# Hybrid decoder layer on 8 cores: the order of weight chunks in projection phase A, and the place of the rotated keys

## The chip, the cores and the metric

One Trainium2 chip; the kernel is one program on 8 cores, which do not talk to each other. The time is device microseconds of the slowest core, as the median of several executions. Each core makes a 128-token by 1024-column piece of the output. Cores 2b and 2b+1 share token block b and take the two halves of the columns; both compute what they share.

## The reference

One layer, float32, 512 tokens, 2048 columns. Two branches of eight heads (a retention with rotated queries and keys, and a sparse attention with an indexer and a top 128 of the keys) share one normed, modulated input and one input projection; an MLP follows.

```python
mod = jax.nn.silu(c) @ w_ada + b_ada
shift1, scale1, gate1, shift2, scale2, gate2 = jnp.split(mod, N_MOD, axis=-1)
h = _modulate(_rms_norm(x, norm1_g), shift1, scale1)
rq, rk, rv, rg, dq, dk, dv, iq, ik, iw = jnp.split(h @ w_in, offs, axis=-1)
rq = _xpos_rotate(rq.reshape(B, L, RET_HEADS, HEAD_DIM), pos)
rk = _xpos_rotate(rk.reshape(B, L, RET_HEADS, HEAD_DIM), pos) * (HEAD_DIM ** -0.5)
...
mix = jnp.concatenate([y_ret, y_dsa], axis=-1) @ w_out
x = x + gate1[:, None, :] * mix
h = _modulate(_rms_norm(x, norm2_g), shift2, scale2)
return x + gate2[:, None, :] * (jnp.square(jax.nn.relu(h @ w_mlp1)) @ w_mlp2)
```

The rotation turns the even and the odd features of a head against each other: `x1*cos - x2*sin` and `x1*sin + x2*cos`, where position times frequency gives the angle.

## The kernel before, in words

**The stream.** Nearly all bytes are weights. SP (SyncE's queue) issues them as one stream of chunks (line 377), 1 MB each but for those of B1 and B4, into a ring of 8 slots, `raw`. A chunk is either two "units" of a projection's weights ("w") or 128 columns of the conditioning matrix ("ada"). Before each issue SP waits until the slot's old chunk has been read: an ada chunk by VectorE (DVE, semaphore `ada_read`), a w chunk by TensorE (PE, semaphore `used`). The order stands in `STREAM` (lines 67 to 79); `ring_plan` gives the slots.

**The phases.** The units run in this order: A (16 units, `rk`, the retention keys, one block of 128 input features each, all 512 tokens, result with features on the partitions), B1 (`dk` and the indexer's keys), B2, B3 (`rv`), B4 (`dv` and the indexer's weights), C1 to C4 (`iq`, `rq`, `rg`, `dq`, of the core's own 128 tokens), WO (the output projection), M1 and M2 (the MLP). A begins at unit 0, B1 at 16, B2 at 24, B3 at 32, B4 at 40, C1 at 48, C2 at 64, C3 at 80, C4 at 96, WO at 112, M1 at 144.

**A unit in A, B, C1, M1 and M2.** The float32 weights are split for fast matmuls: ScalarE (ACT) rounds the chunk into `w_hi` (`split_hi`, line 397 in the trace, one unit at a time, 4 units of room), DVE makes the rest `w_lo` in place (`split_lo`, line 625, one chunk of two units at a time, when ACT has both units). PE multiplies `w_hi` by both halves of `h` (the high pass, `main(u, HI)`, line 880) and `w_lo` by the high half (the low pass, line 883). For a pair of units PE runs high, high, low, low (end of the function of the tensor engine), with small jobs ("slots") between. The other phases (`whole`) take the float32 weights as they are (line 943).

**h is made in A itself.** Input block kt needs two ada chunks: 2kt gives its scale, 2kt+1 its shift (`ada_piece`, line 633: a multiply and sum on DVE). `take_gain1` (lines 638, 641, 647) then makes the gain, adds the bias to the shift, and scales the block of x; ACT adds the shift into h's high half (`h_high`, line 413), and DVE makes the low half (`h_low`, line 661). In `STREAM` four ada chunks, for two blocks, come ahead of their w chunk. ACT's order in A is h_high(u), split_hi(u); DVE's is ada, ada, gain and x, ada, h_low, ada, gain and x, then split_lo, h_low.

**Slots.** `slot(u)` of each engine holds the work hung between the units. ACT and DVE do `slot(u - 4)` when they come to unit u, ACT ahead of `split_hi(u)`, and DVE ahead of `split_lo`. The tables of unit numbers (`ROTATE_AT`, `RQ_TURN_AT`, `RET_AT`, `GATE_AT`, `YR_TURN_AT`) say where. What is touched:

- At the end of A ACT copies the eight banks into `rkT` (line 397, eight `rkT<-bank`). Two heads share two tiles of `rkT`: tile 2j holds the even features of heads 2j (partitions 0 to 63) and 2j+1 (64 to 127), and tile 2j+1 the odd ones. DVE rotates such a pair of tiles in four slots, units 17, 19, 21 and 23 (`rotate`, lines 352 to 357), in place.
- At unit 25 PE sums squares of B1's keys (line 1038), which waits for ACT's squares (`k_squared`, line 431, ACT's slot 24).
- At units 85 and on: `rq` is rotated by DVE and transposed by PE; then for each of the eight heads PE does query by key (line 1083, two products of 64 partitions for each of four token blocks, for the even and the odd features), DVE multiplies by the decay (line 720), and PE multiplies by the values (line 1091). DVE runs the top 128 (16 rounds, lines 665 and 666) in the same units, at every second unit from 76.
- At unit 106 DVE multiplies by the gates (line 766), and at unit 108 PE transposes the result for WO.

Of the kernel before, what the change touches and what calls it, by code (L numbers as in the profile page):

```python
# [20 lines left out]
ALU = mybir.AluOpType  # L21
# [190 lines left out]
def build(nc, x_all, x_own, vecs, tables, rot_own, masks_in, stream, out):  # L212
# [98 lines left out]
    x_scaled, h_hi, h_ready, h32_ready = sem("x_scaled"), sem("h_hi"), sem("h_ready"), sem("h32_ready")  # L311
# [3 lines left out]
    rk_rotated = sem("rk_rotated")  # L315
# [44 lines left out]
    with nc.Block() as block:  # L360
# [34 lines left out]
        def _(act):  # L395
# [14 lines left out]
            def h_high(kt):  # L410
                act.wait_ge(gain_ready, 2 * kt + 2)
                act.wait_ge(x_scaled, kt + 1)
                act.activation(h[:, :, HI, kt, :], x_in[:, :, LO, kt, :], ACT.Identity,  # L413
                               bias=mod[:, M_SH1 + kt:M_SH1 + kt + 1]).then_inc(h_hi, 1)

            def slot(u):
                if u == U_B1 - 1:
                    act.wait_ge(used, U_B1)
                    for f in range(HEADS):
                        copy(rkT[:, f, :], bank[:, f, :], rk_taken)  # L420
                if u == U_B2 - 1:
# [190 lines left out]
        def _(dve):  # L612
# [23 lines left out]
            def take_gain1(kt):  # L636
                dve.wait_ge(ada_read, 2 * kt + 2)
                dve.scalar_tensor_tensor(gain1[:, kt:kt + 1], mod[:, M_SC1 + kt:M_SC1 + kt + 1], bias_sc1[:, kt:kt + 1],
                                         vec[:, V_N1 + kt:V_N1 + kt + 1], ALU.add, ALU.mult).then_inc(gain_ready, 1)
                col = M_SH1 + kt  # L640
                dve.tensor_tensor(mod[:, col:col + 1], mod[:, col:col + 1], vec[:, V_BIAS + col:V_BIAS + col + 1],
                                  ALU.add).then_inc(gain_ready, 1)
                if kt == 0:
                    dve.wait_ge(rstd1_taken, 1)
                dve.wait_ge(gain_ready, 2 * kt + 1)
# [653 lines left out]
```

## Time and profile before

| What | us |
|---|---|
| median of 3 executions | 866.63 (866.6 to 878.34) |
| the profiled execution | 867.99 |
| its span, core 7, from the first to the last instruction | 866.0 |
| spans of the 8 cores | 859.2 to 866.0 |
| PE busy in the span | 784.8 (91%) |
| DVE busy | 636.4 (73%) |
| ACT busy | 367.8 (42%) |
| bytes moved | 273.07 MB, mean 315 GB/s |

The stream is busy nearly throughout: the page gives a mean busy share of the 16 DMA engines for each fortieth of the span, and most are at 9 tenths. No engine is the bound everywhere, so the question for each stretch is who waits for whom. The clock of PE is given beside each stretch as a share of full speed. Start times in the timelines are microseconds from the start of the span.

### The profile page before, as it was taken

What the parts mean: (1) busy time and instruction counts of PE and PEld (TensorE: products, weight loads), DVE (VectorE), ACT (ScalarE), POOL (GpSimd) and SP (SyncE); (2) the same over time, 40 slices, a digit from 0 to 9 for tenths busy, and PEclk for the clock granted to TensorE, in tenths of its full rate; (3) what the DMA queues carried; (4) which work ended last, traced back from release to release, by engine and by line L of the source; (5) the groups of instructions that cost most, each with busy time, mean ns of one, the idle gap of its engine ahead of it and who ended that gap; (6) DMA issues with size and microseconds to landing.
All of it is one profiled execution on the core that took longest, in us unless ns stands there. A gap on an engine that the chain in (4) does not pass through costs nothing. (4 is left out here: it accounts for less than half of the span.)

```text
span 866.0 us, 8521 instructions; the slowest of 8 cores (859.2 to 866.0 us)
## 1 busy us (share of the span) xinstructions
PE 784.8 (91%) x3272; PEld 583.1 (67%) x3272; DVE 636.4 (73%) x634; ACT 367.8 (42%) x494; POOL 16.1 (2%) x12
## 2 busy tenths in 40 slices
PE   3488888899999999898899999979999999999997
PEld 2366667688888897334565466457877777778775
DVE  4799899599877668477568543377788888778776
ACT  5112212422222136221020343157877878876664
POOL 0100000000100000000011100000000000000000
PEclk8588777788999999999799999989999999999999
DMA  8999999979999899999986979969999999999994
GB/s 258 345 327 339 345 344 321 315 246 299 302 305 305 271 325 345 343 349 333 340 310 247 313 272 334 305 241 297 344 348 347 328 344 347 343 326 339 346 349 178
DMA packets 40168, 273.07 MB, mean 315 GB/s; under 512 B 4288, under 2 KB 4672, under 8 KB 8256
## 3 DMA queue, kind: packets, MB, share of 16 engines
q1 hardware_dynamic: 40128, 272.53, 92.7%
q8 instruction: 26, 0.43, 0.2%
q14 instruction: 14, 0.11, 0.1%
HBM read 271.99 MB, written 0.52 MB: 315 GB/s over the span
## 5 line engine op out<-in xcount | busy, mean ns | idle before, releaser
L625 DVE TENSOR_TENSOR w_lo<-raw,w_hi 128x2048 fp32r<-128x2048 f32 (+2 forms) x128 | 284.7, 2243 | 83.4 <-ACT w_hi L397 81.3
L397 ACT ACTIVATE w_hi<-raw 128x1024 fp32r<-128x1024 f32 (+2 forms) x256 | 254.2, 1037 | 158.2 <-PE bank L880 96.7
L633 DVE CUSTOM_DVE_ANT_0 raw<-raw,c_rows 128x2048 f32<-128x2048 f32 x88 | 200.6, 2288 | 59.1 <-DMA raw<-stream 59.0
L880 PE MATMUL bank<-h,w_hi 128*128 128x512 f32 x352 | 104.0, 460 | 26.7 <-DVE h L661 19.0
L880 PEld LDWEIGHTS bank<-h,w_hi 128*128 128x128 f32 x352 | 80.2, 231 | 49.2 <-DVE h L661 28.7
L880 PE MATMUL bank<-w_hi,h_hi_t 128*128 128x512 f32 x256 | 100.8, 394 | 0.5 <-issue 0.5
L880 PE MATMUL bank<-w_hi,h_lo_t 128*128 128x512 f32 x256 | 99.7, 389 | 0.0
L880 PE MATMUL bank<-w_hi,h 128*128 128x512 f32 (+1 forms) x448 | 93.5, 364 | 0.1
L943 PE MATMUL bank<-raw,h 128*128 128x512 f32 x192 | 92.1, 621 | 0.0
L880 PEld LDWEIGHTS bank<-w_hi,h 128*128 128x128 f32 x448 | 76.8, 191 | 13.3 <-issue 0.5
L883 PE MATMUL bank<-w_lo,h_hi_t 128*128 128x512 f32 x256 | 69.4, 393 | 7.0 <-DVE w_lo L625 7.0
L943 PEld LDWEIGHTS bank<-raw,h 128*128 128x128 f32 x192 | 35.3, 195 | 40.9 <-issue 39.9
L883 PEld LDWEIGHTS bank<-w_lo,h_hi_t 128*128 128x128 f32 x256 | 47.4, 188 | 19.9 <-DVE w_lo L625 10.4
L880 PEld LDWEIGHTS bank<-w_hi,h_hi_t 128*128 128x128 f32 x256 | 48.2, 188 | 10.7 <-issue 0.8
L880 PEld LDWEIGHTS bank<-w_hi,h_lo_t 128*128 128x128 f32 x256 | 48.2, 188 | 9.7
L880 PE MATMUL bank<-w_hi,mid_hi_t 128*128 128x512 f32 x128 | 50.0, 391 | 0.0
L880 PE MATMUL bank<-w_hi,mid_lo_t 128*128 128x512 f32 x128 | 49.9, 390 | 0.0
L883 PE MATMUL bank<-w_lo,h 128*128 128x512 f32 (+1 forms) x224 | 47.5, 360 | 1.4 <-DVE w_lo L625 1.4
L883 PE MATMUL bank<-h,w_lo 128*128 128x512 f32 x176 | 48.2, 432 | 0.0
L413 ACT ACTIVATE h<-x_in,mod 128x512 fp32r<-128x512 f32 x16 | 11.6, 724 | 86.1 <-DVE x_in L647 86.1
L883 PEld LDWEIGHTS bank<-h,w_lo 128*128 128x128 f32 x176 | 38.3, 217 | 7.8
L883 PEld LDWEIGHTS bank<-w_lo,h 128*128 128x128 f32 x224 | 37.9, 188 | 8.4 <-DVE w_lo L625 2.3
(145 smaller groups left out, 664.1 us busy)
## 6 DMA issues: line engine op xcount, KB each, us to landing
raw<-stream SPq DMA_DIRECT2D x248, 1024.0 KB, 12.0
x_in<-x_all SPq DMA_DIRECT2D x4, 1024.0 KB, 12.4
raw<-stream SPq DMA_DIRECT2D x4, 768.0 KB, 6.7
raw<-stream SPq DMA_DIRECT2D x4, 544.0 KB, 7.3
piece<-x_own SPq DMA_DIRECT2D x1, 1024.0 KB, 9.3
rot_all<-tables SPq DMA_DIRECT2D x1, 512.0 KB, 14.4
piece_more<-masks_in SPq DMA_DIRECT2D x1, 512.0 KB, 7.9
out<-out_t SPq DMA_DIRECT2D x2, 256.0 KB, 2.0
```

Of the source, the lines that this page charges most:

```text
L397: act.activation(dst, src, ACT.Copy, **kw).then_inc(done, 1)
L413: act.activation(h[:, :, HI, kt, :], x_in[:, :, LO, kt, :], ACT.Identity, bias=mod[:, M_SH1 + kt:M_SH1 + kt + 1]).then_inc(h_hi, 1)
L625: dve.tensor_tensor(out_, in_, high, ALU.subtract).then_inc(lo_done, 1)
L633: dve.tensor_tensor_reduce(raw[:, slot_, :], raw[:, slot_, :], c_rows[:], 1.0, 0.0, ALU.mult, ALU.add, mod[:, ADA_COLS[i]:ADA_COLS[i] + 1] ...
L880: last = pe.matmul(dst, a, b, start=start and n == 0, stop=False)
L883: return pe.matmul(dst, a, b, start=False, stop=stop)
L943: last = pe.matmul(bank[:, b, :], x, raw[:, slot_, first + 512 * i:first + 512 * i + 512], start=start, stop=stop)
```

## The change

Four things:

1. In A each w chunk comes ahead of its four ada chunks (the first one behind the first two). DVE does split_lo at the head of a pair, and gains and shifts apart: the gain and the scaled x after an even ada chunk, the shift (`take_shift1`, its own semaphore) after the odd one. ACT splits both units first, and then makes both h_high. PE runs high, low of one unit, then high, low of the next.
2. The rotated keys: DVE's rotation writes its two results to `scr`, and ACT copies them into `rkT` in four copies of 64 partitions, so that each head lies in one tile, 128 partitions. Query by key is then one product of 128 partitions for each token block. The columns of `rq`'s weights are put in the order that fits.
3. `ROTATE_AT` is 17, 20, 23, 27 in place of 17, 19, 21, 23.
4. `RQ_TURN_AT` goes from 85 to 87, `RET_AT` from 87 to 88, `GATE_AT` with it from 106 to 107, `YR_TURN_AT` from 108 to 110.

```diff
 for kt_ in range(KT):
+    if kt_ % 2 == 0 and kt_:
+        STREAM.append(("w", kt_))
     STREAM += [("ada", 2 * kt_), ("ada", 2 * kt_ + 1)]
-    if kt_ % 2:
-        STREAM.append(("w", kt_ - 1))
+    if kt_ == 0:
+        STREAM.append(("w", 0))
...
-RQ_TURN_AT = U_C3 + 5
-RET_AT = U_C3 + 7
+RQ_TURN_AT = U_C3 + 7
+RET_AT = U_C3 + 8
 GATE_AT = RET_AT + 2 * HEADS + 3
-YR_TURN_AT = GATE_AT + 2
+YR_TURN_AT = GATE_AT + 3
-ROTATE_AT = [U_B1 + 1 + 2 * j_ for j_ in range(4)]
+ROTATE_AT = [U_B1 + 1, U_B1 + 4, U_B1 + 7, U_B2 + 3]
...
             def h_high(kt):
-                act.wait_ge(gain_ready, 2 * kt + 2)
                 act.wait_ge(x_scaled, kt + 1)
+                act.wait_ge(shift_ready, kt + 1)
...
+                if u in ROTATE_AT:
+                    j = ROTATE_AT.index(u)
+                    act.wait_ge(rk_rotated, j + 1)
+                    for e in range(2):
+                        for half_ in range(2):
+                            act.activation(rkT[64 * half_:64 * half_ + 64, 2 * j + e, :], scr[64 * e:64 * e + 64, half_, :],
+                                           ACT.Copy).then_inc(rk_placed, 1)
...
             for u in range(U_END):
-                if u < U_B1:
-                    h_high(u)
                 if u >= SPLIT:
                     slot(u - SPLIT)
+                if u == 0:
+                    h_high(0)
                 if not whole(u):
                     split_hi(u)
+                if u < U_B1 and u % 2:
+                    if u > 1:
+                        h_high(u - 1)
+                    h_high(u)
...
             def take_gain1(kt):
-                dve.wait_ge(ada_read, 2 * kt + 2)
+                dve.wait_ge(ada_read, 2 * kt + 1)
...
-                col = M_SH1 + kt
-                dve.tensor_tensor(mod[:, col:col + 1], mod[:, col:col + 1], vec[:, V_BIAS + col:V_BIAS + col + 1],
-                                  ALU.add).then_inc(gain_ready, 1)
...
+            def take_shift1(kt):
+                col = M_SH1 + kt
+                dve.wait_ge(ada_read, 2 * kt + 2)
+                dve.tensor_tensor(mod[:, col:col + 1], mod[:, col:col + 1], vec[:, V_BIAS + col:V_BIAS + col + 1],
+                                  ALU.add).then_inc(shift_ready, 1)
...
+                    need(dve, rk_placed, 4 * j)
+                    own.step(dve.tensor_tensor(scr[:, 0, :], x2_, sin, ALU.mult))
+                    own.link(dve.tensor_tensor(scr[:, 1, :], x1, sin, ALU.mult))
+                    own.step(dve.tensor_tensor(x1, x1, cos, ALU.mult))
+                    own.link(dve.tensor_tensor(x2_, x2_, cos, ALU.mult))
+                    own.link(dve.tensor_tensor(scr[:, 0, :], x1, scr[:, 0, :], ALU.subtract))
+                    dve.tensor_tensor(scr[:, 1, :], x2_, scr[:, 1, :], ALU.add).then_inc(rk_rotated, 1)
...
                     if i < EARLY:
+                        if i % 4 == 2 and i > 2:
+                            h_low(i // 2 - 1)
                         if i % 2:
+                            take_shift1(i // 2)
+                        else:
                             take_gain1(i // 2)
-                        elif i % 4 == 2:
-                            h_low(i // 2 - 1)
+                        if i in (1, EARLY - 1):
+                            h_low(i // 2)
...
-                    if u < U_B1:
-                        h_low(u + 1)
+                    if 0 < u < U_B1:
+                        h_low(u - 1)
...
                         for b in range(NB):
-                            for e in range(2):
-                                f = 2 * j + e
-                                last = pe.matmul(bank[:, INNER_B, P * b:P * b + P], rkT[part, f, P * b:P * b + P],
-                                                 rqT[f // 4][part, P * (f % 4):P * (f % 4) + P], start=e == 0, stop=e == 1)
+                            last = pe.matmul(bank[:, INNER_B, P * b:P * b + P], rkT[:, hd, P * b:P * b + P],
+                                             rqT[hd // 4][:, P * (hd % 4):P * (hd % 4) + P], start=True, stop=True)
...
+                if u < U_B1:
+                    for v in (u, u + 1):
+                        main(v, HI)
+                        main(v, LO)
+                        slot(v)
+                    continue
```

DVE in A, one pair of units, before. `w_lo` is split_lo, `h` is h_low, the wide ISA row is an ada chunk and the 128x1 one its sum, `gain` and `mod` the gain and the shift, `x_in` the scaled block of x.

```order
L625 TENSOR_TENSOR w_lo<-raw,w_hi 128x2048
L661 SCALAR_TENSOR_TENSOR h<-x_in,mod,h 128x4x128
L633 ISA raw,mod<-raw,c_rows 128x2048
L633 ISA mod 128x1
L633 ISA raw,mod<-raw,c_rows 128x2048
L633 ISA mod 128x1
L638 SCALAR_TENSOR_TENSOR gain_81<-mod,bias_sc_84,vec 128x1
L641 TENSOR_TENSOR mod<-mod,vec 128x1
L647 SCALAR_TENSOR_TENSOR x_in<-x_in,gain_81,rstd_61 128x4x128
```

DVE in A, one pair of units, in the changed kernel (its line numbers are its own).

```order
L638 TENSOR_TENSOR w_lo<-raw,w_hi 128x2048
L677 SCALAR_TENSOR_TENSOR h<-x_in,mod,h 128x4x128
L646 ISA raw,mod<-raw,c_rows 128x2048
L646 ISA mod 128x1
L651 SCALAR_TENSOR_TENSOR gain_81<-mod,bias_sc_84,vec 128x1
L657 SCALAR_TENSOR_TENSOR x_in<-x_in,gain_81,rstd_61 128x4x128
L646 ISA raw,mod<-raw,c_rows 128x2048
L646 ISA mod 128x1
L662 TENSOR_TENSOR mod<-mod,vec 128x1
```

The gain and the scaled x have moved ahead of the second ada chunk, and the shift stands alone behind it.

ACT from the last pair of A to B2, before. `h` is h_high, `w_hi` is split_hi (768 wide in B1), `rkT<-bank` the copies at A's end, `dkT<-bank` those at B1's end, `t_62` the squares for which PE waits at unit 25.

```order
L413 ACTIVATE h<-x_in,mod 128x4x128
L397 ACTIVATE w_hi<-raw 128x1024
L397 ACTIVATE w_hi<-raw 128x768 x3
L397 ACTIVATE rkT<-bank 128x512 x8
L397 ACTIVATE w_hi<-raw 128x768 x5
L397 ACTIVATE w_hi<-raw 128x1024 x3
L397 ACTIVATE dkT<-bank 128x512 x3
L397 ACTIVATE w_hi<-raw 128x1024
L431 ACTIVATE t_62<-dkT 128x512 x3
```

The same stretch of ACT in the changed kernel, where `rkT<-scr` are the placing copies.

```order
L415 ACTIVATE h<-x_in,mod 128x4x128 x2
L399 ACTIVATE w_hi<-raw 128x768 x3
L399 ACTIVATE rkT<-bank 128x512 x8
L399 ACTIVATE w_hi<-raw 128x768 x2
L428 ACTIVATE rkT<-scr 64x512 x4
L399 ACTIVATE w_hi<-raw 128x768 x3
L428 ACTIVATE rkT<-scr 64x512 x4
L399 ACTIVATE w_hi<-raw 128x1024 x3
L428 ACTIVATE rkT<-scr 64x512 x4
L399 ACTIVATE dkT<-bank 128x512 x3
L399 ACTIVATE w_hi<-raw 128x1024
L440 ACTIVATE t_62<-dkT 128x512 x3
```

Three groups of four placing copies now stand between B1's and B2's `w_hi`, the second ahead of B2's first `w_hi` and the third ahead of the squares. A fourth follows later in B2.

## Rows read from the trace of the kernel before

**Rows 1.** Stretches of core 7: busy time of each engine, granted clock, DMA share.

```profile
core 7: us, PE busy (x) PEld busy (x) DVE busy (x) ACT busy (x) POOL busy (x), PEclk, DMA share, GB/s
60.00:80.00 20.00, 18.10 (x63) 14.23 (x64) 18.13 (x20) 3.45 (x4) 0.00 (x0) 0.76 0.99 334
160.00:180.00 20.00, 19.22 (x71) 15.53 (x70) 11.75 (x10) 6.32 (x11) 0.00 (x0) 0.78 0.75 253
340.00:360.00 20.00, 20.00 (x74) 11.69 (x73) 9.19 (x6) 5.51 (x9) 0.00 (x0) 1.00 1.00 342
440.00:460.00 20.00, 20.00 (x98) 12.76 (x97) 17.26 (x28) 4.78 (x9) 2.28 (x2) 1.00 0.74 261
560.00:580.00 20.00, 13.88 (x49) 9.10 (x48) 12.24 (x25) 9.26 (x19) 0.55 (x1) 0.83 0.69 256
```

**Rows 2.** Timeline of DVE, phase A: start us, us, then the idle time before.

```profile
31.72 0.75 DVE L647 SCALAR_TENSOR_TENSOR x_in<-x_in,gain,rstd 128x512 f32<-128x512 f32 x1 [3.35 <-ACT rstd L397]
...
56.74 2.29 DVE L625 TENSOR_TENSOR w_lo<-raw,w_hi 128x2048 fp32r<-128x2048 f32 x1 [1.79 <-ACT w_hi L397]
...
64.15 0.22 DVE L638 SCALAR_TENSOR_TENSOR gain<-mod,bias_sc,vec 128x1 f32<-128x1 f32 x1
...
64.29 0.15 DVE L641 TENSOR_TENSOR mod<-mod,vec 128x1 f32<-128x1 f32 x1
...
64.41 0.75 DVE L647 SCALAR_TENSOR_TENSOR x_in<-x_in,gain,rstd 128x512 f32<-128x512 f32 x1
...
73.09 2.29 DVE L625 TENSOR_TENSOR w_lo<-raw,w_hi 128x2048 fp32r<-128x2048 f32 x1 [1.80 <-ACT w_hi L397]
...
157.03 0.75 DVE L661 SCALAR_TENSOR_TENSOR h<-x_in,mod,h 128x512 fp32r<-128x512 f32 x1
```

**Rows 3.** Timeline of ACT, one pair of units in phase A.

```profile
120.43 0.72 ACT L413 ACTIVATE h<-x_in,mod 128x512 fp32r<-128x512 f32 x1 [4.28 <-DVE x_in L647]
121.06 1.04 ACT L397 ACTIVATE w_hi<-raw 128x1024 fp32r<-128x1024 f32 x1
```

**Rows 4.** Timeline of PE, phase A, and the start of B2.

```profile
92.45 5.80 PE L880 MATMUL bank<-h,w_hi 128*128 128x512 f32 x16 [2.30 <-DVE h L661]
...
206.51 7.56 PE L880 MATMUL bank<-w_hi,h 128*128 128x512 f32 x32
...
217.54 2.73 PE L1038 MATMUL bank<-ones,t 128*128 128x1 f32 x24
```

**Rows 5.** Timeline of ACT from the end of A to B2.

```profile
167.87 4.03 ACT L397 ACTIVATE rkT<-bank 128x512 f32<-128x512 f32 x8 [9.83 <-PE bank L883]
...
175.21 0.85 ACT L397 ACTIVATE w_hi<-raw 128x768 fp32r<-128x768 f32 x1 [1.86 <-PE bank L880]
...
190.96 1.06 ACT L397 ACTIVATE w_hi<-raw 128x1024 fp32r<-128x1024 f32 x1 [5.45 <-PE bank L880]
...
206.72 1.58 ACT L397 ACTIVATE dkT<-bank 128x512 f32<-128x512 f32 x3 [5.24 <-PE bank L883]
...
209.12 1.16 ACT L431 ACTIVATE t<-dkT 128x512 f32<-128x512 f32 x2
```

**Rows 6.** Timeline of DVE in B1.

```profile
180.96 0.69 DVE L352 TENSOR_TENSOR scr<-rkT,rot_all 128x512 f32<-128x512 f32 x1
...
185.07 1.76 DVE L625 TENSOR_TENSOR w_lo<-raw,w_hi 128x1536 fp32r<-128x1536 f32 x1
...
202.92 2.29 DVE L633 CUSTOM_DVE_ANT_0 raw<-raw,c_rows 128x2048 f32<-128x2048 f32 x1
```

**Rows 7.** Timeline of PE, the retention heads.

```profile
419.48 3.78 PE L1083 MATMUL bank<-piece,rkT 64*128 64x128 f32 x16 [3.84 <-DVE piece L720]
...
443.24 2.05 PE L1083 MATMUL bank<-piece,rkT 64*128 64x128 f32 x16
...
447.04 1.05 PE L1091 MATMUL bank<-rv,piece 128*128 128x128 f32 x8
...
480.81 1.26 PE L886 MATMUL bank<-ident,piece 128*128 128x128 f32 x8 [2.01 <-DVE piece L766]
```

More of the change, by code:

```diff
@@ L310, in build @@
     half_set, mod_taken, gain_ready = sem("half_set"), sem("mod_taken"), sem("gain_ready")
-    x_scaled, h_hi, h_ready, h32_ready = sem("x_scaled"), sem("h_hi"), sem("h_ready"), sem("h32_ready")
+    x_scaled, shift_ready, h_hi, h_ready, h32_ready = sem("x_scaled"), sem("shift_ready"), sem("h_hi"), sem("h_ready"), sem("h32_ready")
     rk_taken, b1_taken, k_squared, k_summed, kms_ready, krstd_ready, krstd_spread, k_ready = (
@@ L314, in build @@
         sem("krstd_spread"), sem("k_ready"))
-    rk_rotated = sem("rk_rotated")
+    rk_rotated, rk_placed = sem("rk_rotated"), sem("rk_placed")
     rv_taken, dv_taken = sem("rv_taken"), sem("dv_taken")
@@ L434, in slot @@
                     act.wait_ge(k_ready, 3)
-                    act.wait_ge(rk_rotated, 4)
+                    act.wait_ge(rk_placed, 16)
                     for b, at_ in enumerate((4, 5, 6, 7)):
@@ L673, in slot @@
                     j = ROTATE_AT.index(u)
+                    x1, x2_ = rkT[:, 2 * j, :], rkT[:, 2 * j + 1, :]
+                    cos, sin = rot_all[:, 0, :], rot_all[:, 1, :]
                     dve.wait_ge(rk_taken, 2 * j + 2)
                     dve.wait_ge(const_landed, 64)
-                    rotate(dve, own, rkT[:, 2 * j, :], rkT[:, 2 * j + 1, :], rot_all[:, 0, :], rot_all[:, 1, :],
-                           scr[:, 0, :], scr[:, 1, :], rk_rotated, j + 1)
+                    need(dve, rk_placed, 4 * j)
[5 more added lines that the diff above has]
+                    dve.tensor_tensor(scr[:, 1, :], x2_, scr[:, 1, :], ALU.add).then_inc(rk_rotated, 1)
                 if u == U_C1 + 1:
@@ L707, in slot @@
                         dve.wait_ge(rq_taken, i + 1)
-                        x4 = rq_nat[i].rearrange("p (j e n) -> p j e n", j=2, e=2)
-                        cos, sin = (rotq[:, s, :].unsqueeze(1).to_broadcast([P, 2, P]) for s in range(2))
-                        ta, tb = (rq_scr[:, 256 * s:256 * s + 256].rearrange("p (j n) -> p j n", j=2) for s in range(2))
+                        x4 = rq_nat[i].rearrange("p (h e n) -> p h e n", h=4, e=2)
+                        cos, sin = (rotq[:, s, 0:64].unsqueeze(1).to_broadcast([P, 4, 64]) for s in range(2))
+                        ta, tb = (rq_scr[:, 256 * s:256 * s + 256].rearrange("p (h n) -> p h n", h=4) for s in range(2))
                         rotate(dve, own, x4[:, :, 0, :], x4[:, :, 1, :], cos, sin, ta, tb, rq_rotated, i + 1)
@@ L1074, in slot @@
                     if not odd and hd < HEADS:
-                        j, part = hd // 2, slice(64 * (hd % 2), 64 * (hd % 2) + 64)
                         if hd == 0:
                             pe.wait_ge(rqT_ready, 2)
-                            pe.wait_ge(rk_rotated, 4)
+                            pe.wait_ge(rk_placed, 16)
                         need(pe, inner_ready, hd)
                         for b in range(NB):
-                            for e in range(2):
-                                f = 2 * j + e
-                                last = pe.matmul(bank[:, INNER_B, P * b:P * b + P], rkT[part, f, P * b:P * b + P],
-                                                 rqT[f // 4][part, P * (f % 4):P * (f % 4) + P], start=e == 0, stop=e == 1)
+                            last = pe.matmul(bank[:, INNER_B, P * b:P * b + P], rkT[:, hd, P * b:P * b + P],
+                                             rqT[hd // 4][:, P * (hd % 4):P * (hd % 4) + P], start=True, stop=True)
                         last.then_inc(inner_done, 1)
@@ L1237 @@
     rq, rk, rv, rg, dq, dk, dv, iq, ik, iw = (win[:, a:b] for a, b in zip([0] + cuts, cuts + [win.shape[1]]))
-    rq, rk = paired(rq), paired(rk)
+    rq = rq.reshape(D, HEADS, P // 2, 2).transpose(0, 1, 3, 2).reshape(D, HW)
+    rk = paired(rk)
     cols = lambda a: arr(a).reshape(-1, P).T
```

2 lines of the change are left out of this document (1 added, 1 removed).

## The prediction

> **What bounds the kernel now.** I read the stretches first, then the timelines of DVE, ACT and PE through A and B, and last the retention heads. The stretches [rows 1] show three regimes. In A (60 to 80 us) PE is busy 18.10 of 20 and DVE 18.13, with the stream's engines at 0.99. At A's end (160 to 180) the stream falls to 0.75: the ring is full, so the consumers set the time. At 340 to 360 it is at 1.00, the stream's own stretch. At 440 to 460 PE is busy for all 20 us and the stream has 0.74, and at 560 to 580 it has 0.69. So the stream holds slack both ahead of its own stretch (325 to 424) and behind it; its own stretch starts from chunks whose slots PE frees. A delay of PE in A or B makes the stream idle longer and arrives whole at the end, and a gain of PE at 424 to 480 uses idle time of the stream and arrives too.
>
> In A the pace is DVE's. From one split_lo to the next there are 73.09 - 56.74 = 16.35 us [rows 2], and the only idle time in it is 1.79 for ACT's second w_hi, since ACT does h_high and then that unit's split behind the last scaled x [rows 2, 3].
>
> **A, a pair of units.** In the changed order ACT must do h_high(2k-1), which waits for the last shift of the pair, and only then both splits of the next pair; DVE's next instruction is the split_lo that waits for both. The DVE bubble is then the h_high (0.63 from its start to the next, 121.06 - 120.43), one split of 1.04 and one more of about 1.0 [rows 3], 2.7 us with the hand-over, in place of 1.79: +0.95. The early w chunk does not help, because the bubble is ACT's order and not a late chunk. The shift (0.15, at 64.29) stood between the gain (0.22 from 64.15) and the x that waited for it (64.41), where it cost nothing [rows 2]. Now it stands alone, between 0.15 and 0.27; I take 0.2, twice, less 0.13 for one gain whose wait h_low hides: +0.25. A pair takes 16.35 + 1.2 = 17.55 us.
>
> **A, from first to last.** The first scaled x is at 31.72 in both, as it waits for rstd [rows 2]. Behind it come x 0.7, the ada chunk that used to be done during that wait 2.2, its shift and the two-split bubble to 37.7, split_lo 2.2, ada 2.2, gain and x 1.05, ada 2.2 and shift 0.3: 45.6. Seven pairs of 17.55 bring the last shift to 168.5 and the last h_low, behind its h_high, to 170.1. Before it ended at 157.8 [rows 2]. Part comes back at the end of A, as PE needed 167.87 - 157.8 = 10.1 us behind it (the start of the rkT copies [rows 5]): one high pass and two low ones. Now unit 14 is free at 165.2, and two units remain. A unit is 24 matmuls of 512 columns: at 7.56/32 = 0.236 us that is 5.7 us, and at 5.80/16 = 0.36, the first high pass after an idle time, 8.7 [rows 4]. I take 6.8, nearer to the first: 165.2 + 13.6 = 178.8. Term A: **+11** (bounds +9 and +15). The saving in A of PE's own waits is none, since each unit is now released singly, 8.8 us apart, and done before the next.
>
> **B1 and B2: the placing copies.** From here I count in before's clock, everything being 11 later. The keys' rotation in DVE stays at six instructions (180.96 to 185.07 [rows 6]). New are sixteen copies on ACT. The nearest row is the eight copies from banks in 4.03, 0.50 each [rows 5]; four are 2.0 to 2.5, and I take 2.1. They stand in ACT's queue ahead of splits, and wait there for DVE's rotation.
> - Unit 17: split_hi(21) was done at 176.1 [rows 5]; now it ends at 185.07 + 2.1 + 0.85 = 188.0, and DVE's split_lo for 20 and 21 waits for it, 3 us late. PE comes to that unit later, so it costs nothing there.
> - Unit 20: the rotation stands in front of split_hi(24), which was done at 192 [rows 5], while PE starts B2 at 206.51 [rows 4]. DVE gets to this rotation behind three ada chunks. The third started at 202.92 [rows 6]; without any wait for the stream it now ends at 202.6, and at 207.1 if each lands as long after its slot is free as before. The rotation 4.1, four copies 2.1 and a split 1.06 make it 209.9 to 214.4. PE stalls 3.4 to 7.9 us.
> - Unit 23: the second split of B2 1.0 and split_lo 2.2 (DVE free at 213.1 to 217.6), three ada chunks 6.6, the rotation 4.1, four copies 2.1, the dkT copies 1.5, split_hi(27) 1.0, the first square 0.6: 229.1 to 233.6. PE needed the square at 217.54 [rows 4] and it was there since about 209.7 [rows 5]. So PE's job at unit 25 starts 11.6 to 16.0 us late, first stall included.
> - Unit 27 comes some 8 us ahead of its need, and costs nothing.
>
> Term B: **+13.5** (bounds +3, if DVE has more lead than I see, and +17 with some slow matmuls after the stalls). Behind the waiting copies are ACT's splits, behind these DVE's split_lo and its ada reads, and for those reads SP waits; so the stream stands too and cannot catch up.
>
> **Retention.** Query by key of a head is 16 records in 2.05 us with 64 partitions; 8 records over 128 partitions take 1.05 [rows 7], 1.0 less a head. Head 0 lies in the stream's stretch; heads 1 to 7 give 7.0, and the first of them 0.9 more, as it ran slowly (3.78 [rows 7]). PE's wait of 2.01 for the gated product at 480.81 [rows 7] goes, as the transposes are two units later and the gate one. The wait of 3.84 ahead of head 1 stays about the same: DVE's product now stands behind a top-128 round, and PE has one unit more to do meanwhile. In all -9.9; DVE, busy 17.26 of 20 at 440 to 460 [rows 1], allows 20 - 17.26 = 2.7 in 20 us there, or 7.7 in 57 us, where it rather than PE would lead. I take **-9.5** (bounds -3 and -10). The rotation of rq works on as many elements, and its two units of delay are covered, since heads start later as well. The order of slots in the ring is new, but each wait of SP is for a read that is long past.
>
> **The sum.** 867.99 (the profiled execution: span 866.0 and 2.0 around it) + 11 + 13.5 - 9.5 = 883.0. The median shown, 866.63, lies 1.4 lower, so 881.6, or **882 us**, 1.8% slower.
>
> **The rivals.**
> - *The B2 stalls are mostly hidden.* For it: DVE loses one rotation in B1 (unit 19), and may come to unit 20 with more lead. Against: ACT's queue order puts copies ahead of the first split of B2 and ahead of the squares. B costs 3: 871.
> - *The stream sets the end, and takes up every delay* (the other side). If in A and B the stream went on filling slots while PE waits, its own stretch at 340 to 424 would begin on time, and only the retention's gain would be left: 881.6 - 24.5 = 857, 1.1% faster. It decides from the point where the stream does not idle more before 325 than it did. For it: share 1.00 at 340 to 360. Against: 0.75 at 160 to 180 [rows 1], a ring that is full already.
> - *The retention gives little.* DVE with its top-128 rounds and gates leads: -3 in place of -9.5: 888.
> - *The clock in A.* The granted clock is 0.76 at 60 to 80, a mixture of the two levels of 1.2 and 2.4 GHz [rows 1], and a high pass after a wait of 2.30 took 5.80 [rows 4]. With a wait ahead of each unit, PE could stay at the lower level: 24 x 0.472 = 11.3 us a unit against 8.8 between units, +2.5 for some 14 units: 917. The Trainium skill (TensorE: Matmul & The Clock Gate, "HAM oscillation — how this bites in real kernels") says that matmul bursts parted by waits can each start at the throttled clock; by it alone this rival would be the likeliest. The row bears out a slow start, but not one that lasts.
> - *A does get faster.* Five chunks, 5.24 MB, at 334 GB/s [rows 1] are 15.7 us, 0.65 less than a pair takes now: -5 in A, with B and the retention as forecast 866. ACT's order speaks against it.
>
> **How the numbers follow.** Forecast 0.50, with a range of its own of 875 to 889; stalls hidden 0.17; the stream takes up all 0.13; little from retention 0.12; clock 0.05; A faster 0.03. The range is 858 to 892: it leaves out the clock, the best end of the stream's case and tails. About 2% (17.3 us, below 849.3 or above 884.0) is what a measurement of this kernel can tell from no change. Over 2% slower: 0.2 of the forecast's half, 0.10 of little retention, the clock 0.05 and a little of the rest, 0.37. Over 2% faster needs the stream's case and more: 0.03. Within 2%: 0.60.
>
> **What would show it.** In the changed profile DVE's idle time before split_lo in A should be about 2.7 for each pair, with pairs 17.5 apart, and the rkT copies should start near 179. PE should wait for ACT's w_hi at the start of B2 (3 to 8 us) and for the squares at unit 25 (6 to 9). Each head should have 8 records in about 1.05, and the wait for the gated product should be gone. The stream's share should fall in A and at B2, and rise at 440 to 480. I am wrong if the rkT copies start before 172, or if B2's first two jobs come without waits, or if the shift seen at 220 us is gone by 424.

## The result, and the profile after

The changed kernel took 882.56 us as the median of 5 executions (881.25 to 901.51); the kernel before, run on the same chip beside it, 878.34 as the median of 5 (866.6 to 889.23). Of both, one die was disturbed in some executions, and the ratio leaves those out: 1.0182, 95% interval 1.0157 to 1.0206. The profiled execution took 882.56 with a span of 880.8 on core 2, 14.8 more than the 866.0 of before.

The same events in both traces (start, us) say where that came from. PE's idle time and its slow matmuls are in these differences.

| Event | before | after | later by | gained or lost since the event above |
|---|---|---|---|---|
| the rkT copies at A's end | 167.87 | 176.34 | 8.5 | +8.5 |
| first matmul of B2 | 206.51 | 224.77 | 18.3 | +9.8 |
| PE's job at unit 25 | 217.54 | 244.49 | 27.0 | +8.7 |
| C1 | 324.1 | 353.6 | 29.5 | +2.5 |
| the last C2 run ahead of the heads | 383.36 | 407.17 | 23.8 | -5.7 |
| first matmul of WO | 487.1 | 498.7 | 11.6 | -12.2 |
| M2 | 766.5 | 778.3 | 11.8 | +0.2 |
| end of PE | 860.8 | 875.4 | 14.6 | +2.8 |

The table compares the slowest core of each, 7 before and 2 after. The last line is no effect that I can give to the change: from M2 to the end the eight cores of before needed 93.5 to 97.8 us, and those of the changed kernel 93.5 to 97.2.

The stretches of the changed kernel, columns as in [rows 1]:

```profile
60.00:80.00 20.00, 16.55 (x60) 12.79 (x60) 15.95 (x20) 4.34 (x6) 0.00 (x0) 0.83 1.00 332
180.00:200.00 20.00, 20.00 (x77) 16.60 (x77) 15.25 (x15) 6.65 (x10) 0.00 (x0) 0.81 0.88 291
200.00:220.00 20.00, 15.15 (x58) 12.22 (x56) 14.85 (x17) 0.00 (x0) 0.00 (x0) 0.81 0.83 265
220.00:240.00 20.00, 14.80 (x48) 11.71 (x48) 13.80 (x15) 6.76 (x10) 0.00 (x0) 0.66 0.67 238
240.00:260.00 20.00, 15.51 (x61) 13.55 (x62) 13.48 (x12) 8.47 (x12) 4.25 (x1) 0.71 0.71 233
325.00:424.00 99.00, 97.56 (x437) 63.84 (x436) 66.58 (x61) 34.97 (x53) 0.00 (x0) 1.00 0.99 339
424.00:480.00 56.00, 46.98 (x189) 27.63 (x188) 47.22 (x84) 8.61 (x15) 5.49 (x3) 0.94 1.00 339
560.00:580.00 20.00, 16.81 (x40) 7.13 (x38) 7.46 (x9) 5.50 (x10) 0.00 (x0) 1.00 0.99 325
```

And those stretches of the kernel before that the rows ahead of the prediction don't hold:

```profile
200.00:220.00 20.00, 20.00 (x97) 16.97 (x96) 17.64 (x19) 6.10 (x9) 0.00 (x0) 0.93 0.92 292
220.00:240.00 20.00, 20.00 (x96) 16.93 (x96) 16.71 (x20) 4.23 (x5) 4.25 (x1) 0.91 0.94 299
325.00:424.00 99.00, 88.10 (x279) 46.47 (x278) 68.94 (x81) 28.75 (x43) 0.00 (x0) 0.95 1.00 342
424.00:480.00 56.00, 54.80 (x236) 33.07 (x234) 42.03 (x75) 6.38 (x11) 4.55 (x4) 0.96 0.82 290
```

Three things are to be seen. At 200 to 260 PE loses 14.5 us of busy time, and its granted clock falls to 0.66 and 0.71, between the two levels of 1.2 and 2.4 GHz. The stream falls there to 0.67 of its time: it stands with PE, as forecast. But at 325 to 480 and at 560 to 580 it is at 0.99 to 1.00, where before had 0.82 at 424 to 480 and 0.69 at 560 to 580 [rows 1]: part of what it missed it makes up where the kernel before left it room.

Half of the -5.7 in the table is a wait of the kernel before that the changed one has no more; the other half is slow matmuls around it. DVE waited 4.35 for an ada chunk from the stream, ACT for DVE's piece behind it, and PE for ACT:

```profile
362.30 2.29 DVE L633 CUSTOM_DVE_ANT_0 raw<-raw,c_rows 128x2048 f32<-128x2048 f32 x1 [4.35 <-DMA raw<-stream]
...
365.10 0.60 ACT L459 ACTIVATE piece<-bank 128x512 f32<-128x512 f32 x1 [7.00 <-DVE piece L696]
...
365.74 1.12 PE L1064 MATMUL bank<-dkT,piece 64*128 64x512 f32 x2 [2.83 <-ACT piece L459]
```

**A.** Timeline of DVE of the changed kernel; the rows answer to [rows 2].

```profile
29.95 0.75 DVE L657 SCALAR_TENSOR_TENSOR x_in<-x_in,gain,rstd 128x512 f32<-128x512 f32 x1 [3.80 <-ACT rstd L399]
...
46.54 2.29 DVE L638 TENSOR_TENSOR w_lo<-raw,w_hi 128x2048 fp32r<-128x2048 f32 x1 [2.74 <-ACT w_hi L399]
...
64.10 2.29 DVE L638 TENSOR_TENSOR w_lo<-raw,w_hi 128x2048 fp32r<-128x2048 f32 x1 [2.75 <-ACT w_hi L399]
...
167.53 0.75 DVE L677 SCALAR_TENSOR_TENSOR h<-x_in,mod,h 128x512 fp32r<-128x512 f32 x1 [0.85 <-ACT h L415]
```

The wait ahead of each split_lo is 2.75 in place of 1.79, and a pair takes 64.10 - 46.54 = 17.56. ACT's rows for the same pair show why: the row at 62.08, both splits, has no idle time ahead of it and starts as soon as the h_high of 61.45 is through, so it waited for that h_high and for no chunk.

```profile
61.45 0.72 ACT L415 ACTIVATE h<-x_in,mod 128x512 fp32r<-128x512 f32 x1 [5.47 <-DVE mod L662]
62.08 1.99 ACT L399 ACTIVATE w_hi<-raw 128x1024 fp32r<-128x1024 f32 x2
```

**B1 and B2.** Timelines of the changed kernel: PE, then ACT, then DVE. They answer to [rows 4], [rows 5] and [rows 6].

```profile
211.82 3.32 PE L910 MATMUL bank<-h,w_lo 128*128 128x512 f32 x12
224.77 10.60 PE L907 MATMUL bank<-w_hi,h 128*128 128x512 f32 x32 [9.62 <-ACT w_hi L399]
235.21 4.37 PE L910 MATMUL bank<-w_lo,h 128*128 128x512 f32 x16
244.49 5.28 PE L1065 MATMUL bank<-ones,t 128*128 128x1 f32 x24 [4.91 <-ACT t L440]
```

```profile
221.06 2.58 ACT L428 ACTIVATE rkT<-scr 64x512 f32<-64x512 f32 x4 [22.59 <-DVE scr L700]
223.66 2.95 ACT L399 ACTIVATE w_hi<-raw 128x1024 fp32r<-128x1024 f32 x3
238.65 2.59 ACT L428 ACTIVATE rkT<-scr 64x512 f32<-64x512 f32 x4 [12.03 <-DVE scr L700]
241.26 1.57 ACT L399 ACTIVATE dkT<-bank 128x512 f32<-128x512 f32 x3
```

```profile
207.02 2.29 DVE L646 CUSTOM_DVE_ANT_0 raw<-raw,c_rows 128x2048 f32<-128x2048 f32 x1 [2.14 <-DMA raw<-stream]
...
212.26 2.29 DVE L646 CUSTOM_DVE_ANT_0 raw<-raw,c_rows 128x2048 f32<-128x2048 f32 x1 [2.74 <-DMA raw<-stream]
...
216.96 0.68 DVE L695 TENSOR_TENSOR scr<-rkT,rot_all 128x512 f32<-128x512 f32 x1
```

Read backwards from PE's 224.77: it waits for the first split of B2, that one for four copies (221.06), these for the rotation (216.96 to 221.0), and that for ada chunks which reach DVE late. ACT stands idle for 22.59 us meanwhile, although the splits that stand behind the copies in its queue need nothing from the rotation. The four copies take 2.58, 0.65 each.

**The heads.** Timeline of PE of the changed kernel; the rows answer to [rows 7].

```profile
443.88 2.07 PE L1107 MATMUL bank<-piece,rkT 128*128 128x128 f32 x8 [7.21 <-DVE piece L743]
...
457.00 1.05 PE L1107 MATMUL bank<-piece,rkT 128*128 128x128 f32 x8
457.90 1.88 PE L970 MATMUL bank<-raw,h 128*128 128x512 f32 x4
459.62 1.05 PE L1115 MATMUL bank<-rv,piece 128*128 128x128 f32 x8
...
462.23 1.05 PE L1107 MATMUL bank<-piece,rkT 128*128 128x128 f32 x8
...
496.15 1.04 PE L913 MATMUL bank<-ident,piece 128*128 128x128 f32 x8
```

And two rows of the kernel before, a head's length apart:

```profile
436.74 2.05 PE L1083 MATMUL bank<-piece,rkT 64*128 64x128 f32 x16
...
443.24 2.05 PE L1083 MATMUL bank<-piece,rkT 64*128 64x128 f32 x16
```

From head to head it is 6.50 before and 462.23 - 457.00 = 5.23 after: 1.27 less, not 1.0. From start to start the products of a head give 1.08 (0.90 in place of 1.98), and each of the two groups of projection matmuls 0.1 (1.72 in place of 1.82). The gated product is no longer waited for (496.15). The wait ahead of head 1 grew from 3.84 to 7.21; e4_tables_alone has 7.54 there with the old products, so the later unit numbers made it.

### The profile page after: what moved, and what is told of

It reads as the page before. It is cut to its first block and busy times, and to the rows that moved or that the text cites. A ratio compares the mean times of both kernels' runs of the same rounds, so it can differ in the third digit from the quotient of the medians.

```text
span 880.8 us, 8402 instructions; the slowest of 8 cores (871.0 to 880.8 us)
## 1 busy us (share of the span) xinstructions
PE 779.4 (88%) x3208; PEld 578.6 (66%) x3208; DVE 637.6 (72%) x634; ACT 376.5 (43%) x510; POOL 16.1 (2%) x12
## 5 line engine op out<-in xcount | busy, mean ns | idle before, releaser
L907 PE MATMUL bank<-h,w_hi 128*128 128x512 f32 x352 | 106.6, 468 | 35.3 <-DVE h L677 28.8
L907 PE MATMUL bank<-w_hi,h 128*128 128x512 f32 (+1 forms) x448 | 96.7, 373 | 9.6 <-ACT w_hi L399 9.6
L907 PEld LDWEIGHTS bank<-w_hi,h 128*128 128x128 f32 x448 | 79.2, 197 | 23.8 <-ACT w_hi L399 10.1
L970 PE MATMUL bank<-raw,h 128*128 128x512 f32 x192 | 89.1, 604 | 0.0
L415 ACT ACTIVATE h<-x_in,mod 128x512 fp32r<-128x512 f32 x16 | 11.6, 724 | 110.8 <-DVE mod L662 110.8
```

Of the source, the lines that this page charges most:

```text
L907: last = pe.matmul(dst, a, b, start=start and n == 0, stop=False)
L970: last = pe.matmul(bank[:, b, :], x, raw[:, slot_, first + 512 * i:first + 512 * i + 512], start=start, stop=stop)
```

## The experiments

The ratio is always to the kernel before, run on the same chip in the same session. The chip of the first four gave before a median of 877.74 us, not 866.63, so their times aren't to be set beside 882.56, only their ratios. The others but e9 and e10 ran on one more chip. All event times below are of the profiled execution of each, on its slowest core unless said otherwise.

| Kernel, core | A's end | B2 | job at 25 | C1 | head 1 | WO | end of PE |
|---|---|---|---|---|---|---|---|
| before, 7 | 167.9 | 206.5 | 217.5 | 324.1 | 419.5 | 487.1 | 860.8 |
| after, 2 | 176.3 | 224.8 | 244.5 | 353.6 | 443.9 | 498.7 | 875.4 |
| e1_a_undone, 2 | 168.2 | 217.0 | 236.7 | 349.4 | 442.5 | 497.3 | 876.5 |
| e2_a_alone, 6 | 176.3 | 209.9 | 229.3 | 335.5 | 430.7 | 495.6 | 877.8 |
| e3_copies_behind, 2 | 175.0 | 208.6 | 225.0 | 333.0 | 432.1 | 487.1 | 869.8 |
| e4_tables_alone, 0 | 168.1 | 201.6 | 216.7 | 324.3 | 423.7 | 485.8 | 866.7 |
| e6_after_again, 4 | 176.4 | 225.0 | 244.7 | 354.7 | 446.2 | 501.3 | 880.6 |
| e7_splits_first, 6 | 162.3 | 216.3 | 236.0 | 346.1 | 437.9 | 492.9 | 872.0 |
| e8_both, 4 | 161.8 | 199.3 | 216.8 | 322.9 | 421.4 | 484.0 | 867.6 |
| e11_heads_again, 7 | 166.8 | 200.3 | 211.2 | 325.4 | 428.2 | 482.2 | 860.3 |
| e12_calm_again, 6 | 162.9 | 201.5 | 214.1 | 331.5 | 426.1 | 482.9 | 860.8 |

The slowest core is not the same one each time, and the granted clock of the traced cores differs: on core 4 of e8_both it was 0.81 at 424 to 480, on core 6 of e7_splits_first 0.94. So here are the same events as medians over all eight cores:

| Kernel | A's end | C1 | head 1 | WO | end of PE |
|---|---|---|---|---|---|
| before | 167.9 | 323.9 | 414.6 | 481.2 | 857.1 |
| after | 175.3 | 353.2 | 443.4 | 498.3 | 873.0 |
| e1_a_undone | 167.6 | 345.9 | 437.5 | 492.7 | 871.0 |
| e3_copies_behind | 174.8 | 332.5 | 430.6 | 485.7 | 866.2 |
| e6_after_again | 174.7 | 353.2 | 444.6 | 499.6 | 878.0 |
| e7_splits_first | 162.1 | 343.2 | 435.0 | 490.1 | 867.6 |
| e8_both | 161.6 | 322.6 | 420.4 | 475.9 | 855.5 |

**e1_a_undone**: the changed kernel with A as before (order of chunks, gain and shift, order of ACT, DVE and PE in A).

```diff
-    if kt_ % 2 == 0 and kt_:
-        STREAM.append(("w", kt_))
     STREAM += [("ada", 2 * kt_), ("ada", 2 * kt_ + 1)]
+    if kt_ % 2:
+        STREAM.append(("w", kt_ - 1))
```

> The changed kernel with phase A as it was before (order of chunks, of ScalarE, of VectorE and of TensorE in A); the placing copies, the spread rotations and the retention stay changed. The traces of before and after differ by 8.5 us at the end of A. Theory (delays of A pass whole to the end): 882.5 - 8.5 = 874 us, rkT copies from about 168, the waits of B2 as large as in the changed kernel (first w_hi about 9.6 us late, squares about 5). Rival (the stream's stretch takes delays up): less than 3 us gained, 880 or more.

Ratio 1.0061 (1.0013 to 1.0108), 886.75 us, against 1.0182 with A changed, measured in another session: 1.2%, some 10 us, come back, so the ratios speak for the theory (the delay of A passes to the end) and against the rival of less than 3 us. The slowest cores alone would say otherwise: of 8 us at A's end 4 are left at C1 and 1.4 at head 1. By the medians it is 7.7 at A's end, 7.3 at C1, 5.9 at head 1 and 2.0 at the end, and against e6_after_again 7.0 to 7.3 at all four. The wait at B2 is there without the change in A (9.95 ahead of 216.96), so A does not make it.

**e2_a_alone**: the kernel before with the change in A and nothing else.

```diff
     STREAM += [("ada", 2 * kt_), ("ada", 2 * kt_ + 1)]
-    if kt_ % 2:
-        STREAM.append(("w", kt_ - 1))
+    if kt_ == 0:
+        STREAM.append(("w", 0))
```

> The kernel before with the change of phase A alone. Theory: VectorE waits 2.75 us ahead of each split_lo of A, pairs of 17.55, A ends 8 to 9 us later, and the whole takes 866.6 + 8.5 = 875. Rival (the stream's own stretch takes up to 5.6 us back, as the two traces show for the whole change): 869.5. Second rival: A's order gains nothing and costs nothing: 866.6.

889.5 us, ratio 1.0104 with a wide interval (0.9969 to 1.0239): the time doesn't settle it. The trace does: A's end is at 176.3 as in the changed kernel. PE then reaches B2 at 209.9, without a wait, and unit 25 at 229.3, 19.4 us behind it and not 11.0 as before, though no copies stand in the way there. PE's timeline has the reason:

```profile
222.85 6.58 PE L896 MATMUL bank<-w_lo,h 128*128 128x512 f32 x16 [5.58 <-DVE w_lo L631]
```

DVE makes this w_lo at 220.51, behind a rotation (216.40) that stands behind three ada chunks with waits for the stream of 0.35, 0.96 and 1.83. So a late A alone brings a rotation into the way of B2's first split_lo.

**e3_copies_behind**: the changed kernel, with ACT's four groups of copies behind the splits of units 21, 25, 29 and 31.

```diff
+PLACE_AFTER = [21, 25, 29, 31]
...
                 if not whole(u):
                     split_hi(u)
+                if u in PLACE_AFTER:
+                    place(PLACE_AFTER.index(u))
```

> The changed kernel with ScalarE's placing copies moved behind the splits that they held up (behind the splits of units 21, 25, 29 and 31), nothing else. Theory: the copies' place in ScalarE's queue makes both waits of B2; with it gone TensorE starts B2 at once, 21 us are saved at 320 us, less the 5.6 that the stream's stretch gave back before: 882.5 - 21 + 5.6 = 867; the rest of the delay (A, 8.5) and the retention's gain (12) then stand alone, which would give 863. Rival (the rotation's own time on VectorE makes the waits): waits of more than 5 us stay at B2 and the time is 875 or more.

877.9 us, ratio 0.9975 (0.9935 to 1.0014). B2 starts at 208.6 in place of 224.8. Timeline of PE:

```profile
208.56 7.41 PE L910 MATMUL bank<-w_hi,h 128*128 128x512 f32 x32
219.66 5.53 PE L913 MATMUL bank<-w_lo,h 128*128 128x512 f32 x16 [3.69 <-DVE w_lo L641]
225.03 2.77 PE L1068 MATMUL bank<-ones,t 128*128 128x1 f32 x24
```

The wait of 9.62 is gone, and the 32 matmuls take 7.41 instead of 10.60. What is left is a wait for split_lo, since DVE still has the rotation ahead of it. So about 2% hung on where 16 small copies stand in a queue: the changed kernel's own ratio (1.0182) is from another session, but C1 comes 20.7 us sooner by the medians. Of those, 13 to 14 are left at head 1 and 7 to 12 at the end (against after and e6_after_again).

**e4_tables_alone**: the kernel before with the changed places of the rotation of rq, of the heads and of the gate.

```diff
-RQ_TURN_AT = U_C3 + 5
-RET_AT = U_C3 + 7
+RQ_TURN_AT = U_C3 + 7
+RET_AT = U_C3 + 8
...
-YR_TURN_AT = GATE_AT + 2
+YR_TURN_AT = GATE_AT + 3
```

> The kernel before with the later unit numbers alone (rq transposes at 87, heads from 88, gate at 107, transposes at 110). Theory: the wait of 2.0 us for the gated product goes, and the heads keep their 16 records in 2.05: 864.6. Rival (the later numbers are worth more, since TensorE has another unit to do while it waits for VectorE's first product): 862 or less. Rival: no change, 866.6.

873.79 us, ratio 0.9951 (0.9916 to 0.9987): 4.3 us for three numbers, without any change in the matmuls. That is nearer to the first rival (4.6 us) than to the theory (2.0), but the interval holds both.

**e5_before_again and e6_after_again**: both kernels once more.

> The kernel before, unchanged, for a trace of it on the chip of the experiments, where it took a median of 877.7 us against 866.6 in the first session. Theory: the stream moves fewer bytes a second at full share here (333 to 341 GB/s in the experiments' pages against 343 to 349), A and B keep their times (A ends at about 168, C1 begins at about 324) and the difference comes after 325, where the stream sets the pace. Rival: the PE clock is lower and all phases are longer.

> The changed kernel, unchanged, for a time and a trace on the chip of the experiments. Theory (stream takes up delays here more, since it is slower): ratio 1.010 or less, with A's end at 176, C1 at 353 and the heads at about 444, no later than with A undone (442.5). Rival (terms add up as in the first session): ratio 1.018.

The first gave 888.72 in two executions and no ratio. Its slowest core had a mean granted clock of 0.907, against 0.931 in the first trace, and does not part the theory from the rival. Cores 2 to 5, at 0.951 to 0.961, do: the median of their C1 is 323.0, as in the first trace (322.8 on its four cores with such a clock), and that of their end 862.4 against 857.2, so the difference comes behind C1, as the theory has it. The second gave 1.0252 (1.0122 to 1.0381), 897.28 us: above the 1.010 that a stream taking up every delay would give. That theory fell; it had come from the slowest cores of e1_a_undone.

**e7_splits_first**: the changed kernel, with ACT's splits of a pair ahead of the last h_high of the pair before.

```diff
                 if u < U_B1 and u % 2:
                     if u > 1:
-                        h_high(u - 1)
-                    h_high(u)
+                        h_high(u - 2)
+                    h_high(u - 1)
+                if u == U_B1 - 1:
+                    h_high(u)
```

> The changed kernel with another order of ScalarE in A alone: both splits of a pair come ahead of the last h_high of the pair before. Theory: the wait of 2.75 us ahead of each split_lo of A is ScalarE's order; without it a pair takes 14.8 us on VectorE, and the stream (5.24 MB a pair, 335 GB/s) holds it at 15.5 or so: A ends 12 to 15 us earlier than in the changed kernel (161 to 164), the heads 2 to 5 us earlier, as the stream takes up the rest. Rival (the wait is for something else, a chunk or TensorE): A's end stays at 176.

892.29 us, no ratio. The trace shows the order of ACT to be what made A slow: A's end comes at 162.3, 14 us ahead of the changed kernel in the same session and 5.6 ahead of before. At B2 only 8.7 of the 14 are left: the copies wait for the rotation as they did, and that for an ada chunk that DVE begins 8.7 us sooner and no more (206.25 against 214.99), with waits for the stream of 3.62, 0.82 and 1.38 ahead of it and its two forerunners. The 8.7 last to the end (872.0 against 880.6), through C1, the heads and WO: by the medians 10.0 at C1, 9.6, 9.5, and 10.4 at the end.

**e8_both**: e3 and e7 together.

```diff
+PLACE_AFTER = [21, 25, 29, 31]
...
+                        h_high(u - 2)
+                    h_high(u - 1)
```

> The changed kernel with both edits on ScalarE: splits first in A, and the placing copies behind the splits. Theory: A ends at 161 to 164, B2 starts without a wait, C1 begins 8 to 12 us ahead of the kernel before, and the stream, which then hardly idles before 325, sets the end: 866 to 870 here, ratio 0.988 to 0.993 against before. Rival (each gain is lost to the stream): the same as with the copies behind alone, 0.9975.

871.86 us, ratio 0.9889 (0.9819 to 0.9958), as the theory had it, but C1 comes at 322.9, 1 us and not 8 to 12 ahead of before. B2 starts at 199.3. Timeline of DVE, which waits for the stream ahead of the rotation:

```profile
196.45 2.29 DVE L651 CUSTOM_DVE_ANT_0 raw<-raw,c_rows 128x2048 f32<-128x2048 f32 x1 [3.75 <-DMA raw<-stream]
...
205.17 0.69 DVE L700 TENSOR_TENSOR scr<-rkT,rot_all 128x512 f32<-128x512 f32 x1
...
209.15 2.28 DVE L643 TENSOR_TENSOR w_lo<-raw,w_hi 128x2048 fp32r<-128x2048 f32 x1
```

PE's low pass waits 4.78 for that w_lo: the rotation at unit 20 is itself in the way of B2's first split_lo. By the medians the copies' new place gives 20.6 us at C1 against e7_splits_first, 14.6 at head 1 and 12.1 at the end.

**e9_heads_alone and e11_heads_again** (the same kernel twice): A as before, the heads as changed, and rotations and copies where neither meets B2's first units.

```diff
+ROTATE_AT = [U_B1 + 1, U_B1 + 3, U_B2 + 3, U_B2 + 5]
+PLACE_AFTER = [21, 23, 31, 33]
```

> The changed kernel with A undone, and with rotations and placing copies out of the way of B2: rotations at units 17, 19, 27 and 29, copies behind the splits of units 21, 23, 31 and 33. What is left of the change is the placement, the 128-partition products and the later unit numbers. Theory: A ends at 168, B2 and its job at unit 25 start without a wait (205 and 217, C1 at 324), as in the kernel before, and the retention gives 8 to 12 us: ratio 0.986 to 0.990 (868 against 877.7). Rival (the stream takes most of the retention's gain too, as it took A's): 0.993 to 0.996, like the later numbers alone.

> A second run of e9 (e9 gave a B2 without waits, at 205 and 217 us, but all its timed runs were of a disturbed chip). Expected as before: ratio 0.986 to 0.990; rival 0.993 to 0.996.

**e10_calm and e12_calm_again** (again one kernel): the same tables, with the new A and its splits first.

> As the one before, but with the changed order of A and both splits ahead of the last h_high. Theory: what kept B2 waiting when both edits were made is the second rotation, ahead of the split_lo of B2's first pair and behind ada chunks late from the stream; at unit 19 it is out of the way. A ends at 162, B2 starts at 199 and its job at unit 25 at 211 (217 with both edits), and the ratio is 0.978 to 0.984. Rival (the stream is the bound before 325 once A is short): C1 no earlier than the 322.9 of both edits, ratio 0.989.

> A second run of e10 for the same reason. Its trace had A's end at 160 and B2 at 198 and 211 us. Expected: ratio 0.978 to 0.984; rival 0.989, as with both edits.

e9 (900.62 us) and e10 (892.26) have no ratio; before took 904.29 beside them. Of the second pair, the heads alone came to 867.91 us, ratio 0.9885 (0.9851 to 0.992), and with the new A to 871.26 us, ratio 0.9876 (0.984 to 0.9912), against 878.68 for before. So the heads with their later unit numbers are worth about 10 us, of which e4_tables_alone gave 4.3 for the numbers alone. With the rotation out of the way PE needs 10.9 us from B2 to its job at unit 25 in e11_heads_again, as before, and 12.6 in e12_calm_again. The new A with its splits first adds nothing that can be measured, as the rival of e12_calm_again has it (0.989, not 0.978 to 0.984), though A ends 4 us sooner. The stretch 180 to 240 of e12_calm_again, first core 0 and then core 3:

```profile
180.00:240.00 60.00, 54.78 (x251) 45.88 (x250) 45.91 (x44) 17.68 (x24) 4.25 (x1) 0.94 0.99 311
...
180.00:240.00 60.00, 60.00 (x249) 50.85 (x247) 46.51 (x47) 17.81 (x24) 4.25 (x1) 0.79 0.98 307
```

The stream is at 0.98 and 0.99 in both, and at 1.00 on cores 0 and 7 of e11_heads_again: where nothing stalls PE, the stream has no slack behind A to give. Core 0 did as many matmuls as core 3, at a higher clock, and waited in between. The median over the eight cores of PE's end is 1 us sooner than in e11_heads_again (855.8 against 856.9), and on the slowest core it is 860.8 against 860.3.

## Why the prediction was right or wrong

The number, 882, is within 1 us of the median, and inside the range. It came out by terms that were wrong in opposite directions, so that it lies so close is luck. The steps that failed are term B, +13.5 with an upper bound of +17, which measured +21.0; "so the stream stands too and cannot catch up"; and the sizes of the terms of A and of the retention.

- **A, a pair of units: right.** Forecast wait 2.7 and pair 17.55; measured 2.75 and 17.56. e7_splits_first shows the cause to be ACT's order: with it turned, DVE's wait fell to 1.85, 0.71 and 1.08 in three pairs on end, and the pairs to 15.5 and 15.9. There ACT waits for the w chunk (5.19 ahead of 72.35), so the stream sets the pace, near the 15.7 of the rival "A does get faster", and A's end comes 5.6 ahead of before, where that rival had 5. It fell for the changed kernel by ACT's order, as forecast.
- **Term A: +11 forecast, +8.5 measured**, just under the lower bound of 9. The step "The first scaled x is at 31.72 in both" failed: it was at 29.95, because GpSimd's root took 1.03 and not 2.94 (last section). That is 1.8. The two last units took 6.4 each and not 6.8, 0.8 more. The stream's share fell in A as forecast, though not from the start: 1.00 at 60 to 80, 0.89 at 120 to 140, where before had 0.99.
- **The clock in A, a rival at 917, fell.** At 60 to 80 the granted clock was 0.83, and 0.76 before [rows 1], although PE waited more. Single high passes after a wait were slow (5.80 at 93.20, behind 2.56 of idle), others after one of 1.94 were not (4.49 at 110.75). The Trainium skill (TensorE: Matmul & The Clock Gate, "HAM oscillation — how this bites in real kernels") says, of a kernel with longer waits than these, that each burst behind a wait starts at the throttled clock. Here only some did.
- **Term B: +13.5 forecast, +21.0 measured** (29.5 - 8.5), outside its bounds. The places and the chain were right, both stalls among them. The sizes: 9.8 at B2 against 3.4 to 7.9, as DVE's ada chunks came later (waits for the stream of 2.14 and 2.74) and four copies took 2.6 and not 2.1; and then the matmuls behind each stall, which I had left to a word about the upper bound. The 32 of the first high pass took 10.60 in place of 7.56, the low pass 4.37 in place of 3.79, the sums at unit 25 5.28 in place of 2.73: 6.2 together. e3_copies_behind confirms both: with the copies behind the splits, the wait and the slow high pass went, and the ratio fell from about 1.02 to 0.9975. One thing the forecast's chain does not name: the second rotation on DVE also holds up B2's first split_lo by itself (3.69 in e3_copies_behind, 4.78 in e8_both, 5.58 in e2_a_alone).
- **"So the stream stands too and cannot catch up": half wrong.** It stood (0.67 at 220 to 240). But on the slowest core 5.7 came back at C1 and C2. There PE had waited for the stream before, by way of ACT and DVE: the wait of 2.83 shown with the result. From C1 to the last C2 run PE's idle time fell from 4.3 to 1.4, and its busy time by 2.9, at a granted clock of 1.00 in place of 0.97. Over the medians of the cores only 1.7 came back there: five of before's eight cores had no such stall. So a delay passes nearly whole where PE comes behind the stream (e7_splits_first against e6_after_again: 10.0 at C1, 9.6 at head 1), and a gain is cut where PE comes up with it (e3_copies_behind: 20.7 at C1, 13 to 14 at head 1, with 3.90 of the same wait at 375.68). The rival that the stream takes up every delay is no better: the delay at WO was 11.6, and e6_after_again gave 1.025.
- **Retention: -9.5 forecast, -12.2 measured**, past the bound of -10. The heads were forecast at 1.0 each and gave 1.27. "The wait of 3.84 ahead of head 1 stays about the same" was wrong: it became 7.21. For it, waits of 1.02 and 1.79 ahead of transposes before the heads went. PE's idle time in the stretch is the same in both, some 9 us; the gain is all in busy time: 1.27 for each head behind the second, and 3 from head 1 to head 2, where before's matmuls ran slowly (10.76, against 7.80 after). DVE, which by my bound might lead, took 47.22 of 56 at 424 to 480. It made all of PE's waits there (7.21, 0.20 and 1.61), but from head 1 on PE set the pace.
- **The sum.** Forecast +11 + 13.5 - 9.5 = +15.0; measured +8.5 + 21.0 - 5.7 - 12.2 + 3.0 = +14.6. Too much in A (2.5) and too little from the heads and the stream (8.4) stood against too little in B (7.5) and in the rest (3.0). By the medians over cores the terms are +7.4 + 21.9 - 1.7 - 10.5 - 1.2 = +15.9: A and B are off in the same way, the stream's part is small and the retention's nearly as forecast.

What stays open: what share of the 4.3 us of e4_tables_alone comes from which of its three numbers, and what the changed kernel would give in the session of e1 to e4, where it was not run.

## What to carry to other kernels

An engine's queue is in order, so a cheap instruction that waits for another engine costs what stands behind it, not itself: 16 copies of 0.65 us at the head of splits cost some 20 us at C1 and 7 to 12 at the end; behind the splits PE waits for none of them. Ask of each one added what it waits for, and put it behind the work that PE needs next.

Price a stall of PE with the slow matmuls behind it (here 6 us on 14.5 of idle). And before adding the terms of two stages, ask who is ahead between them, PE or the stream: a delay passed there nearly whole, and of a gain of 21 us 7 were lost. And read the medians over the cores beside the slowest core: here one stall of the slowest core before (2.83) looked like a rule for all.

## What the runs showed of the hardware

**GpSimd's root took 2.94 us or 1.03, by what VectorE did.** The same 128x4 instruction, first in the changed kernel and then in the one before:

```profile
26.12 1.03 POOL L611 TENSOR_TENSOR ms_x<-ms_x,half 128x4 f32<-128x4 f32 x1 [25.68 <-DVE ms_x L872]
```

```profile
25.98 2.94 POOL L598 TENSOR_TENSOR ms_x<-ms_x,half 128x4 f32<-128x4 f32 x1 [25.54 <-DVE ms_x L849]
```

DVE ran an ada chunk from 25.75 to 28.03 before; in the changed kernel it was idle from 26.15. Over the eight cores of all fourteen traces, 46 roots began while an ada chunk ran on DVE. They took 2.93 to 3.15 us, and each ended 0.88 to 0.90 behind the end of that chunk. The other 66 took 1.03. Two of these are of kernels with the old A, where the chunk came late from the stream. On core 4 of e1_a_undone:

```profile
25.05 1.03 POOL L605 TENSOR_TENSOR ms_x<-ms_x,half 128x4 f32<-128x4 f32 x1 [24.60 <-DVE ms_x L863]
...
25.29 2.29 DVE L640 CUSTOM_DVE_ANT_0 raw<-raw,c_rows 128x2048 f32<-128x2048 f32 x1 [0.39 <-DMA raw<-stream]
```

So in these two cases a root that had begun was not slowed by a chunk that began behind it; each of the 46 that found a chunk running was done only behind that chunk's end. That the two share something is my reading of it.

**Copies.** ACT's copies from one half of the partitions to another took 0.65 us each from start to start (four in 2.58); its copies of 128 partitions from the banks 0.50 (eight in 4.03 [rows 5]).

**The chip.** The kernel before took 866.6 us in two of its first three executions, and 877.7, 886.1 and 878.7 as medians beside the experiments that have ratios. The stream at a share of 0.97 to 1.00 moved 342 GB/s at 325 to 424 in its first trace, and 325 to 340 in the experiments. That the first difference comes from the second is not shown.
